# Order of the expert weights' transfers in a fused encoder block, and six 4-column matmuls

**Profiler page.** How to read it: one execution, slowest core, us unless ns; L and a number is a source line. 1 busy time by engine, 2 the same in 40 slices (tenths; PEclk the granted TensorE clock), 3 DMA queues, 4 the chain that set the end, 5 groups by cost and what they waited for, 6 DMA issues and landing times.

```text
span 1397.3 us, 29943 instructions
## 1 busy us (share of the span) xinstructions
PE 1276.7 (91%) x12121; PEld 635.2 (45%) x12121; DVE 536.4 (38%) x1385; ACT 220.5 (16%) x446; POOL 338.4 (24%) x477
## 2 busy tenths in 40 slices
PE   6999999999699999999989898989898898989896
PEld 3444456555256746444335334444343433343443
DVE  2052453524333333343343433333333434333336
ACT  3052244423000000010000001000000000000002
POOL 2000000023422222234222333332222222333321
PEclk9999999999799999999999999999999999999998
DMA  9310000581899998999999999999999999999984
GB/s 324 113 64 0 27 27 1 188 351 61 346 386 415 408 374 323 397 392 415 411 413 419 415 420 416 415 413 414 415 416 416 412 418 413 419 408 411 414 330 180
DMA packets 62044, 454.15 MB, mean 325 GB/s; under 512 B 15119, under 2 KB 23911, under 8 KB 37436
## 3 DMA queue, kind: packets, MB, share of 16 engines
q1 hardware_dynamic: 40956, 432.18, 74.6%
q0 software_dynamic: 19184, 17.35, 5.7%
q10 hardware_dynamic: 1872, 4.18, 0.9%
HBM read 443.62 MB, written 18.65 MB: 331 GB/s over the span
## 4 chain that ended last, share of the span: by engine, by line
PE 60%; DMA 25%; another core or an unknown queue 9%; DVE 3%; issue 1%; ACT 1%; SPq 0%; DVEq 0%
DMA mem<-in_w 25%; PE bank L831 20%; PE bank L838 17%; PE bank L572 6%; PE bank L565 6%; PE bank L738 4%; PE bank L663 1%; PE bank L614 1%; PE bank L701 1%; PE bank L653 1%; PE bank L708 1%; PE bank L752 0%; DMA mem<-in_x 0%; PE bank L636 0%
## 5 line engine op out<-in xcount | busy, mean ns | idle before, releaser
L831 PE MATMUL bank<-mem 128*32 128x512 f32 x5312 | 589.5, 594 | 10.3 <-DVE mem L1556 10.1
L838 PE MATMUL bank<-mem 128*32 128x256 f32 x5312 | 350.8, 399 | 79.6 <-DMA mem<-in_w 64.3
L831 PEld LDWEIGHTS bank<-mem 128*32 128x32 f32 x5312 | 250.5, 110 | 323.1 <-issue 266.0
L838 PEld LDWEIGHTS bank<-mem 128*32 128x32 f32 x5312 | 201.6, 114 | 227.6 <-DMA mem<-in_w 87.8
L1654 DVE TENSOR_TENSOR mem<-bank,mem 128x512 f32<-128x512 f32 x96 | 64.1, 668 | 407.4 <-PE bank L831 407.4
L1023 POOL DMA_INDIRECT sum_d<-mem x93 | 148.1, 1592 | 16.1 <-issue 16.1
L1225 ACT ACTIVATE mem<-mem 128x256 f32<-128x256 f32 x96 | 43.2, 450 | 606.8 <-DVE mem L1655 606.8
L1011 POOL COPY mem<-mem 128x3 f32 x31 | 6.7, 216 | 526.0 <-issue 526.0
L1679 DVE TENSOR_TENSOR mem<-bank,mem 128x256 f32<-128x256 f32 x96 | 39.4, 422 | 203.7 <-PE bank L838 113.7
L961 POOL DMA_INDIRECT mem<-hn_d,mem x99 | 103.0, 1040 | 31.8 <-issue 31.7
L1231 ACT ACTIVATE mem<-mem 128x256 f32<-128x256 f32 x96 | 47.3, 506 | 332.8 <-DVE mem L1679 274.9
(11 more groups left out here) (247 smaller groups left out, 705.1 us busy)
## 6 DMA issues: line engine op xcount, KB each, us to landing
mem<-in_w SPq DMA_DIRECT2D x192, 2048.0 KB
mem<-in_w_in SPq DMA_DIRECT2D x6, 2048.0 KB, 13.3
mem<-in_w_out SPq DMA_DIRECT2D x1, 4096.0 KB, 15.4
mem<-rel_d ACTq DMA_DIRECT2D x8, 448.0 KB, 5.6
mem<-in_x SPq DMA_DIRECT2D x4, 512.0 KB, 5.5
hn_d<-mem SPq DMA_DIRECT2D x4, 512.0 KB, 15.2
sum_d<-mem SPq DMA_DIRECT2D x4, 512.0 KB
mem<-sum_d SPq DMA_DIRECT2D x4, 512.0 KB, 5.5
```

Source lines behind the costliest of these rows:

```text
L831: m = pe.matmul(bank[r][GR * j:GR * (j + 1), :], XT[:, r, k, :], W1[q][:, k, 512 * j:512 * (j + 1)], start=k == 0, stop=k == NK - 1)
L838: m = pe.matmul(bank[3 + r][GR * j:GR * (j + 1), 0:256], ATT[:, r, 2 * f2 + c, :], W2[:, 2 * f2 + c, 256 * j:256 * (j + 1)], start=f2 == 0 ...
```

**Starting point.**

| what | value |
|---|---|
| median of three runs | 1398.64 us |
| time of the profiled execution | 1399.11 us |
| its span in the trace | 1397.3 us |
| TensorE (PE) busy | 1276.7 us, 91% |
| VectorE (DVE) / GpSimd (POOL) / ScalarE (ACT) busy | 536.4 / 338.4 / 220.5 us |
| bytes moved by DMA | 454.15 MB, mean 325 GB/s |
| chain that ended last | PE 60%, DMA 25% |

**Reference program.**

```python
x = x + concat([dilated_attention(n), bi_gla(n)]) @ w_out   # n = rmsnorm(x) @ w_in, 512 tokens, width 1024
h = rmsnorm(x)
topv, topi = top_k(h @ router_w + router_b, 4)              # 32 experts
def expert_block(xb, e):                                    # float32 throughout
    hh = xb @ w1[e] + b1[e]                                 # 1024 x 2048
    x_glu = minimum(hh[..., ::2], 7); x_lin = clip(hh[..., 1::2], -7, 7)
    act = x_glu * sigmoid(1.702 * x_glu) * (x_lin + 1)
    return act @ w2[e] + b2[e]                              # 1024 x 1024
x = x + sum over the 4 chosen experts of gate * expert_block(h, e)
return rmsnorm(x) * final_g
```

**Patch.** Before, blocks 0 to 3 (pairs 0 and 1) are issued as four parts of W1, then W2; from pair 2 on the order is two parts of W1, W2, two parts of W1. After, pairs 0 to 4 issue W1 and then W2; in pairs 5, 6 and 7 W2 comes behind three, two and one part of W1; from pair 8 on W2 comes first. A part of W1 issued behind W2 has no wait of its own. In 3+3 pairs TensorE also executes one 4-column matmul between `hidden` and `product` of each block, six in all.

```diff
--- before.py
+++ after.py
@@ -391,7 +391,7 @@
 
     USES = NK // 2 + 2
     LATE = 3
-    EARLY = 2
+    LATER = 5
     LAST = ((6, 7, 0, 1), (2, 3, 4, 5))
     STEPS = 9
 
@@ -481,32 +481,32 @@
                          w2[bass.ds(e, 1), :, :].rearrange("e (p f) n -> (e p) f n", f=NF)[:, 4 * f:4 * f + 4, :]
                          ).then_inc(s_w2[f], 16)
 
-
-        for b in range(2 * EARLY):
-            q = b % 2
-            e1 = sp.value_load(EMAP[0:1, b + 1:b + 2], min_val=0, max_val=E - 1)
-            e2 = sp.value_load(EMAP[0:1, b + 2:b + 3], min_val=0, max_val=E - 1)
-            for k in range(NK // 2):
-                sp.wait_ge(s_used, USES * b + k + 1)
-                load_w1(q, k, e2)
-            for f in range(2):
-                sp.wait_ge(s_used, USES * b + NK // 2 + f + 1)
-                load_w2(f, e1)
-
-
-
-        with sp.Fori(EARLY, pairs) as i:
+        def reload(i, q, place):
+
+
+            e1 = sp.value_load(EMAP[0:1, bass.ds(2 * i + (q + 1), 1)], min_val=0, max_val=E - 1)
+            e2 = sp.value_load(EMAP[0:1, bass.ds(2 * i + (q + 2), 1)], min_val=0, max_val=E - 1)
+            for k in range(NK // 2 + 1):
+                if k == place:
+                    for f in range(2):
+                        sp.wait_ge(s_used, 2 * USES * i + (USES * q + NK // 2 + f + 1))
+                        load_w2(f, e1)
+                if k < NK // 2:
+                    if k < place:
+                        sp.wait_ge(s_used, 2 * USES * i + (USES * q + k + 1))
+                    load_w1(q, k, e2)
+
+
+
+        with sp.Fori(0, LATER) as i:
             for q in range(2):
-                e1 = sp.value_load(EMAP[0:1, bass.ds(2 * i + (q + 1), 1)], min_val=0, max_val=E - 1)
-                e2 = sp.value_load(EMAP[0:1, bass.ds(2 * i + (q + 2), 1)], min_val=0, max_val=E - 1)
-                for k in range(NK // 4):
-                    sp.wait_ge(s_used, 2 * USES * i + (USES * q + k + 1))
-                    load_w1(q, k, e2)
-                for f in range(2):
-                    sp.wait_ge(s_used, 2 * USES * i + (USES * q + NK // 2 + f + 1))
-                    load_w2(f, e1)
-                for k in range(NK // 4, NK // 2):
-                    load_w1(q, k, e2)
+                reload(i, q, NK // 2)
+        for n in range(NK // 2 - 1):
+            for q in range(2):
+                reload(LATER + n, q, NK // 2 - 1 - n)
+        with sp.Fori(LATER + NK // 2 - 1, pairs) as i:
+            for q in range(2):
+                reload(i, q, 0)
 
 
         sp.wait_ge(s_used, 2 * USES * pairs + NK // 2)
@@ -843,9 +843,10 @@
 
         def also():
 
+
             return pe.matmul(bank[7][:, 0:4], ident, ident[:, 0:4], start=True, stop=True, skip_group_check=True)
 
-        def expert(i, q, groups):
+        def expert(i, q, groups, level=False):
 
             pe.wait_ge(s_xt, 2 * NG * i + (NG * q + NG))
             for k in range(NK - LATE):
@@ -866,6 +867,9 @@
                     m.then_inc(s_hf, 1)
             if groups < NG:
                 also().then_inc(s_hf, 1)
+
+            if level:
+                also()
 
 
             for r, f in (((0, 0), (1, 0), (0, 1), (2, 0), (1, 1), (2, 1)) if groups == NG else
@@ -890,8 +894,8 @@
         full_pairs = loaded(pe, N_FULL)
         pairs = loaded(pe, N_PAIRS)
         with pe.Fori(0, full_pairs) as i:
-            expert(i, 0, NG)
-            expert(i, 1, NG)
+            expert(i, 0, NG, level=True)
+            expert(i, 1, NG, level=True)
         with pe.Fori(full_pairs, pairs + 1) as i:
             expert(i, 0, NG)
             expert(i, 1, NG - 1)
```

**Estimate beforehand.** The prediction took TensorE to bound the three 3+3 pairs and transfers the thirteen 3+2 pairs. From 1398.6 us it subtracted 7 for the early gap and 17 for the tail: 1374.6, given as 1375 us, range 1369 to 1387.

**After the run.** The edit saved 0.67% of the run time.

The changed kernel takes 1389.69 us (median of four runs, 1388.48 to 1390.24), the kernel before 1398.67 beside it: a ratio of 0.9933, 95% interval 0.9915 to 0.995, so 9 us faster. The prediction was 1375 us, 1369 to 1387. The profiled execution took 1389.32 us, with a span of 1387.5.

The account below looks back on a forecast made before the run.

Parts of the forecast that it names:

- The limit: Whole kernel: three 3+3 pairs bound by TensorE, thirteen 3+2 pairs by transfers (56.7 against 61 us), where order does not alter the rate.
- The early gap, 7 us: Pair 2: DMA almost idle for 8.7 of 10 us; with W1 first, its free parts fill the gap, 7 us won.
- the 2 us of new idle time: Near block 6: the new order adds about 2 us of idle time, and none where W2 moves forward.
- The tail, 17 us: End of the kernel: with W2 first, 15 instead of 32 us remain after the queue's dry point at about 1348 us.
- The six added matmuls: Between hidden and product in 3+3 pairs: they cost under 2 us, where time is later absorbed by the transfers.
- new idle time where W2 stands first: From pair 6 on: queue drains 2 us in each of about 19 blocks, 38 us lost, about 1412 us; slower had chance 0.05.
- the tail alone brings the gain: Rival for the early-order-only run: early gain used up on the way, no difference, 1398 to 1399 us; no chance given.

**Why the prediction missed: the last W1 had not landed.**

The change made the kernel 9 us faster (1389.7 against 1398.7 us, ratio 0.9933, interval 0.9915 to 0.995), where I had forecast 24. Most of the gain comes from a gap in the stream of transfers near 520 us, which the new order fills: with that part of the change alone the kernel took 1389.9 us against 1397.0, 7 us less. The direction, the limit and the two places of the gain were right. The size of the second place, the tail, was not, and the cost of the six added matmuls, which the sum left out, was probably not zero.

**The limit.** I said that the pairs with 3+3 groups are bound by TensorE and the thirteen others by the transfers, where order does not matter. That held in rate: from about 630 us to 1330 both kernels move 403 to 420 GB/s in every slice of the page. A block's transfers take 31.7 us on average, from the landings of its W2, and not 30.5: I had divided the weights by a rate that also holds the rows of tokens.

**The early gap, 7 us.** I said that in pair 2 W2 held back two free parts of W1 for 8.7 us, and that W1 first would win 7. With W1 ahead of W2 in pairs 0 to 4, the old order behind them and no added matmuls, the kernel takes 7 us less (1389.9 against 1397.0, ratio 0.9952, interval 0.9933 to 0.9971), and its transfers land 10 us earlier (median share) from block 4 to the end. The step was right; the 2 us of new idle time that I had subtracted did not show.

**The tail, 17 us: the step that failed.** I said that "the queue ran dry at about 1348 us, with W1 of the last block landed". The rate had indeed fallen from 412 GB/s to 328 in the ten microseconds to 1350, but the last part of that W1 landed in its last share only at 1358.0, with the median share at 1347.0. A falling mean rate says that most DMA engines have finished; a semaphore waits for the slowest, which was 11 us behind. The Trainium skill, page "DMA: Bandwidth & Descriptors", section "Why a DMA increments its semaphore by 16 and not by 1", states that the engines of one transfer finish independently and only the full 16 means that the data has landed; the trace agrees, with those 11 us. The wait that ended at 1348.15 was for something else, the second half of the W2 of the last block but one. SyncE's timeline of the kernel before shows that the last two parts of W1 (L475) were issued behind that W2 (L480):

```profile
1319.38 3.03 SPq L480 DMA_DIRECT2D mem<-in_w  x2
1322.60 0.89 SPq L475 DMA_DIRECT2D mem<-in_w  x2
```

So of the 32 us of work that I counted behind the landed W1, 10 lay ahead of its true landing. That W1 did not hold TensorE up before (it came to the last part only at 1365.8, 8 us after it had landed), but under the new order it does, and every landing counted from it comes later too. From the last W1 to the end of the last product it is 22.5 us before (1358.0 to 1380.5) and 16.9 after (1353.8 to 1370.7): the tail gives 5.6 us, not 17. The times agree: of two kernels without the added matmuls, the one with only the early order changed has a ratio of 0.9952 to the kernel before, and the one with the whole new order 0.9909, so the late half gives about 6 us on top of the early one. On the old early order, the late half (W2 behind one part of W1 in pair 7, first from pair 8 on) gives only 2.7 us (1394.2 against 1397.0, ratio 0.9982, interval 0.9973 to 0.9992). Why it is worth less there stays open.

The miss of the changed kernel's trace can be added up. I expected the last W1 at 1348 - 7 = 1341 us; its median share came at 1340.9, and its last one, which counts, at 1353.8: 12.8 us, 10 of them from the misread landing and 2.8 from an early gain of 4.2 instead of 7 (in this share; what the added matmuls took is part of it). The last W2 came 13.2 us behind it instead of 12. The last half of the product took 3.7 instead of 2.7: 2.7 is half of the last run of matmuls, 5.39 us, but that run holds 96 of the product's 128; half of the product is 64, and these take 3.66 us at the full clock. Together 15.0 us, the distance between my 1355.7 and the 1370.7 of the trace.

**The six added matmuls.** I said that they cost under 2 us, and where it is absorbed, and put nothing for them into the sum. They lengthen each 3+3 block by about 0.4 us (four blocks took 134.3 us on average in three kernels with them and 132.7 in four without; a kernel with them that moved no rows of tokens took 133.1). Without them the changed kernel took 1385.8 us, 12.5 less than before (ratio 0.9909, interval 0.9892 to 0.9925). So they seem to cost about 3.5 us, but the two intervals overlap, and 2.4 us (6 times 0.4) are all that the lengths of the blocks account for. That this is not absorbed is argued and not shown: there TensorE frees the buffers, the transfers start later by as much, and behind it the stream is always full; but the trace of the kernel without them did not show its transfers landing earlier.

Put together, the new order of the first five pairs gives 7 us, W2 moved forward from pair 5 on 6 more, and the added matmuls take back about 3.5, which leaves the 9 measured.

**Rivals.** That new idle time where W2 stands first would make it slower, to 1412 us, did not happen: the queues stay full to 1350. (I had counted 19 blocks for it; W2 stands first only in the 14 of pairs 8 to 14.) That the tail alone brings the gain is refuted by the kernel that has only the early order changed, which wins 7 of the 9 us.

**What makes one share late.** In the changed kernel the distance of the last share from the median grows from 1.4 us at 581 us to 13.8 at the end. With the rows of tokens and results left out of their transfers it is 2.4 at the end, with the bias loads cut to 16 bytes 11, in one run each. So the lag comes with the rows. Which DMA engines they load, and why unevenly, the runs don't show. The lag existed before the change too, and explains why my reading was wrong, not why the kernel is faster.

**What to carry to other kernels.**

Where a kernel is bound by a full stream of transfers, date the end of a transfer by the last of its shares or by the instruction that it releases, never by a fall of the mean rate; here the two were 11 us apart. A gap in such a stream is worth closing wherever it lies, as long as the stream stays full behind it: here a gap of 8.7 us, 850 us before the end, brought 7. A small instruction on the engine that frees the buffers may cost its length as well, if it stands ahead of the stretch that the stream bounds; these runs suggest it and do not settle it. And before counting on a reordered tail, count the work that is still to be done behind the last landing.

**What the runs showed of the hardware.**

- The 16 shares of one 2 MB transfer drift apart in a long full stream: in the changed kernel the last share of W2's second half trails the median by 1.4 us at 581 us and by 13.8 at 1353, some 1.6 us per 100 us. It is not the full queues alone: between 645 and 710 us, with 415 to 416 GB/s, the lag stays at 1.4 to 1.7 us. A gap in the stream closes most of it: in the kernel before the last W2, sent behind one, has a lag of 3.7 us, where the W2 ahead of it had 11.1.
- With 16 MB of row traffic left out, and as many packets still sent, the lag is 2.4 us; with bias loads of four rows cut to one piece of 16 bytes, it is 11 instead of 14. The Trainium skill, page "DMA: Bandwidth & Descriptors", section "Why a DMA increments its semaphore by 16 and not by 1", states that a transfer takes the largest number of engines, at most 16, that divides the slowest dimension of both its sides, and that one of the hardware path, where the profile has the bias loads too (queue q10, hardware_dynamic), takes the lowest-numbered. By that rule four rows would go to four engines and load them more than the others; the 3 us agree with it in sign, but they are one run, and no run here shows which engine is late.
- A 4-column matmul between two phases took 0.38 us by itself; in the one block shown the next phase started 21.1 us after the phase before instead of 20.4, and over a whole block it cost about 0.4 us on average.
- Executions of one kernel differed by up to 5.6 us (1392.75 to 1398.36 us), as much as the parts of this change are worth. Traces of single executions have to be compared by distances inside them, not by absolute times.
